# One layer of a hybrid DeltaNet and retention backbone on eight cores: the squares of keys and queries summed from two bf16 parts

## The chip, the cores and the metric

The kernel runs on all 8 cores of one Trainium2 chip. Each core works on one half of the latent sequence of one of four batches (a core of an odd number gets its sequence reversed), and no core waits for another. The metric is the time in microseconds of the slowest core. A profile is one execution, shown for its slowest core. The engines are PE (TensorE, with its weight loads shown apart as PEld), DVE (VectorE), ACT (ScalarE), POOL (GpSimd) and SP (SyncE, which here only issues DMAs).

## The reference

The layer normalises its input, projects it, runs two groups of heads over context and latent tokens, projects back and ends with a SwiGLU. The change touches one step of the first group, the gated DeltaNet of four heads:

```python
def l2_normalize(t):
    return t * lax.rsqrt(jnp.sum(t * t, axis=-1, keepdims=True) + NORM_EPS)
...
    qkv_a = jnp.concatenate([short_conv(qkv_a[:, :CTX_LEN], cw), short_conv(qkv_a[:, CTX_LEN:], cw)], axis=1)
    q, k, v = [t.reshape(b, tl, N_HEADS_GDN, HEAD_DIM) for t in jnp.split(qkv_a, 3, axis=-1)]
    q = l2_normalize(q) * (HEAD_DIM ** -0.5)
    k = l2_normalize(k)
...
    diff = G[..., :, None] - G[..., None, :]
    decay = jnp.where(incl, jnp.exp(jnp.where(incl, diff, 0.0)), 0.0)
    A = jnp.where(strict, jnp.einsum('nbhid,nbhjd->nbhij', kb, kc) * decay, 0.0)
```

So each key and each query of 128 numbers needs the sum of its squares. The matrix of exponents, `decay`, is the other thing that the change touches.

## The kernel before

**Stages.** A core first makes the modulation and the normed input (to about 152 us of the profile), then the keys, queries and values of head 0 (to 231), then runs the scan of the four heads in turn (to about 945), then retention (to 1419) and the output projection with the SwiGLU (to the end). All instructions are written out by hand in one fixed order for each engine; semaphores tie the engines together. A helper records each operation, so most rows of the profile have the line of a helper (L106 is any matmul, L121 any tensor_tensor) and are told apart by the names of their tiles.

**The scan's order.** The scan is a list of slots (`gdn_plan`). A group is two chunks of 128 tokens in one of two directions; 26 groups make a head, and a new group starts every third slot. A group passes ten stages, one a slot: exponents (stage 0, made by PE and ACT into `Dec`), the scores (1), the start of the triangular inversion (2), its levels, in which PE multiplies, ACT copies to `Xs`, PE multiplies again and DVE merges into a ring of `yT` (3 to 8), and the last product (9). So three or four groups are under way at a time. Beside them, a step of the recurrence runs in each slot.

**The next head's keys, queries and values** are made in the same slots, one block of 512 tokens every three slots: projection in slots 0 and 1 (`pe_next_proj`), the short convolution at the end of slot 2 (`pe_next_conv`), its SiLU in slot 0 of the next three (ACT `th`, then DVE into `kT`, `qT` or `yT`), the squares on POOL right behind it (`pool_sq` into `ksq`), and in slot 2 the sum of the squares on PE (`pe_post`): for each 128 tokens one matmul with the squares as weights and a column of ones as the moving operand. ACT copies the result to `ssb`. Keys make nine blocks (the first of 256 tokens) and queries four, so thirteen blocks a head, and 50 of these matmuls. Head 0 does it before the scan (with two buffers), heads 1 to 3 within the scan of the head before them. Four of the blocks' rounds also carry the output gate of a head (`pe_z`, more matmuls with `wqk`), those with gates in slots 25, 31, 37 and 43. Rounds early in the scans of heads 1 and 2 carry the closing work of the head before (`ysc` on DVE, its transposes on PE).

**POOL in the scan.** In slot 0 its order is: the squares, a sum of outputs where there is one (`pool_output`), and a copy of four identities into the ring for the group that starts (`eye`, the rows COPY yT<-idb). In slot 2 it scales the keys (`Ks`, then yT<-ktg,ekp). PE's stage 2 (rows with Mn and idb) waits for `eye`, and stands right ahead of `pe_post` in PE's order, which waits for the squares (`sq_ok`) and for ACT's copy of the projection of a later block (`u_ok`).

**Dec** holds four matrices of exponents in fp32; group N uses place N % 4. ACT writes it in slot 0 and DVE reads it in slot 1 of the same three.

Of the kernel before, what the change touches and what calls it, by code (L numbers as in the profile page):

```python
# [7 lines left out]
BF16 = mybir.dt.bfloat16  # L8
U8 = mybir.dt.uint8
AF = mybir.ActivationFunctionType  # L10
ALU = mybir.AluOpType
# [193 lines left out]
def build():  # L205
# [20 lines left out]
    def sig(name):  # L226
        return Signal(top.enter_context(nc.semaphore(name)))

    def SB(stack, name, shape, dt):
        return stack.enter_context(nc.sbuf_tensor(name, list(shape), dt))  # L230

    with top:
# [16 lines left out]
        ones_f = cb(CB_ONES)  # L249
# [59 lines left out]
        vF = [SB(esD, "vF", [128, 512], BF16)[:], Mn[:, 0:2].rearrange("p a g x -> p (a g x)"), Mn[:, 2:4].rearrange("p a g x -> p (a g x)")]  # L309
        ksq = [SB(esD, "ksq", [128, 512], F32)[:], Dec[:, 0:2].rearrange("p a g x -> p (a g x)")]  # L310

        adr = [t[:].rearrange("p c x -> p (c x)")[:, 0:4096].bitcast(F32).rearrange("p (k x) -> p k x", x=256) for t in (kT[0], vtok[0])]
        row3 = yT[:, 3, :].bitcast(F32)
        brow = [row3[:, i * 256:(i + 1) * 256] for i in range(2)]; mrow2 = [row3[0:2, (2 + i) * 256:(3 + i) * 256] for i in range(2)]
# [54 lines left out]
        rstd = sig("rstd"); xn = sig("xn"); xnT = sig("xnT"); hTa = sig("hTa"); hTd = sig("hTd")  # L369
        d_wab = sig("d_wab"); gate_pe = sig("gate_pe"); gate_act = sig("gate_act"); gate_dve = sig("gate_dve")  # L370
        d_wqk = [sig("d_wqk%d" % i) for i in range(4)]; diag_ok = sig("diag_ok"); proj = sig("proj"); u_ok = sig("u_ok")
        conv = sig("conv"); th_ok = sig("th_ok"); silu = sig("silu"); sq_ok = sig("sq_ok"); ssp = sig("ssp"); ss_ok = sig("ss_ok"); trp = sig("trp"); tok = sig("tok"); lnk_ok = sig("lnk_ok")
        rsum = sig("rsum"); rsp = sig("rsp"); rrow = sig("rrow"); ekp_ok = sig("ekp_ok"); zp = sig("zp"); zth = sig("zth"); z_ok = sig("z_ok")
        eye = sig("eye"); ktg_ok = sig("ktg_ok"); ks_ok = sig("ks_ok"); kpp_ok = sig("kpp_ok"); decp = sig("decp"); dec = sig("dec"); kkp = sig("kkp"); m_ok = sig("m_ok"); qk_ok = sig("qk_ok")
        xp = sig("xp"); x_ok = sig("x_ok"); edp = sig("edp"); inv = sig("inv"); wtp = sig("wtp"); wt_ok = sig("wt_ok")
# [75 lines left out]
        def fl(ap):  # L451
            return ap.rearrange("p g x -> p (g x)")
# [170 lines left out]
        def pe_post(pe, h, x):  # L623

            w, b, t, n = pb[x]
            c0 = t // 128
            bk = 6 if h else 4 + x % 2
            if w == "v":
                pe.wait_ge(*silu.at(h, x))
            if h and x + 2 < NPB:  # L630
                pe.wait_ge(*u_ok.at(h, x + 2))
            back = 1 if h else 2
            if x >= back and is_conv(x - back):
                pe.wait_ge(*post_done(x - back).at(h, x - back))
            if x >= back + 1 and is_conv(x - back - 1):
                pe.wait_ge(*post_done(x - back - 1).at(h, x - back - 1))
            if w != "v":
                pe.wait_ge(*sq_ok.at(h, x))
                for j in range(n // 128):
                    m = pe.matmul(banks[bk][:, j:j + 1], ksq[0 if h else x % 2][:, j * 128:(j + 1) * 128], ones_f[:, 0:1])  # L640
                m.then_inc(*ssp.up((h, x)))
            else:
                for j in range(n // 128):
                    m = pe.transpose(bank16(bk)[:, j * 128:(j + 1) * 128], vF[0 if h else b % 3][:, j * 128:(j + 1) * 128], idb[:])
                m.then_inc(*trp.up((h, x)))
# [758 lines left out]
        def act_first(act, N, k):  # L1404
            t, r = N % 4, N % 6
            bk = banks[t]
            if k == 0:
                act.wait_ge(*decp.at(N))
                act.activation(fl(Dec[:, t]), bk[:, 0:256], AF.Exp).then_inc(*dec.up(N))
            elif 3 <= k <= 8:  # L1410
                act.wait_ge(*xp.at(N, k - 1))
                act.copy(fl(Xs[:, t]), bk[:, 0:256]).then_inc(*x_ok.up((N, k - 1)))
            elif k == 9:
                act.wait_ge(*wtp.at(N))
                act.copy(fl(WT[r]), bk[:, 0:256]).then_inc(*wt_ok.up(N))
# [146 lines left out]
        def dve_program(dve):  # L1562
# [62 lines left out]
            dve.tensor_scalar(neG[:], eG[:], -1.0, None, ALU.mult).then_inc(*gate_dve.up("neG"))  # L1625
            dve.wait_ge(*gate_dve.at("neG"))
            dve.wait_ge(*gate_act.at("eGl"))
            dve_gdn(dve)
            end_of(dve, 2)

# [178 lines left out]
        def dve_scores(dve, N, g):  # L1809

            t, r = N % 4, N % 6
            bk = banks[t]
            if N < 4:
                dve.wait_ge(*trp.at(0, VL))
            dve.wait_ge(*kkp.at(N))
            dve.scalar_tensor_tensor(fl(Mn[:, t]), bk[:, 256:512], -1.0, fl(Dec[:, t]), ALU.mult, ALU.mult).then_inc(*m_ok.up(N))

        def dve_readout(dve, N, g):
            t, r = N % 4, N % 6
            bk = banks[t]  # L1820
            if g["full"]:
                if N >= 6:
                    S = used[N - 6]
                    if [a for a in steps[S % NST] if a["own"]]:
                        dve.wait_ge(*op.at(S))
                dve.tensor_tensor(fl(qkr[:, r]), bk[:, 0:256], fl(Dec[:, t]), ALU.mult).then_inc(*qk_ok.up(N))

        def dve_merge(dve, N, g, l):
            t, r, d = N % 4, N % 6, g["d"]
# [259 lines left out]
        def pool_sq(pool, h, x):  # L2089
            w, b, t, n = pb[x]  # L2090
            if w == "v":
                return
            pool.wait_ge(*silu.at(h, x))
            back = 1 if h else 2
            src = fl(kT[h % 2][:])[:, t:t + n] if w == "k" else fl(qT[h % 2][:])[:, t - CTX:t - CTX + n]
            pool.tensor_tensor(ksq[0 if h else x % 2][:, 0:n], src, src, ALU.mult).then_inc(*sq_ok.up((h, x)))

        def pool_output(pool, sl):
            if sl["o"]:
# [285 lines left out]
```

## Time and profile before

| | us |
|---|---|
| three runs: median (lowest, highest) | 1855.26 (1853.11, 1988.49) |
| the profiled execution, whole | 1853.26 |
| its span, core 0, the slowest | 1851.6 |
| the other cores' spans | 1827.7 to 1848.7 |
| busy on core 0: PE | 1585.3 (86%) |
| DVE, ACT, POOL | 1012.4, 889.7, 559.7 |

The profiled execution takes 1.7 us more than its span. Its time is 2.0 us under the median of the three runs. The page names PE's matmuls as the largest share of the chain that ended last. The granted clock of TensorE is a mean of 0.934 on core 0; in the scan it is 1.0 from 231 to 940 us. A timeline row has its start in us, its length in us, and in brackets the idle time just ahead of it with what ended it; rows of one form that follow each other are merged (x8 is eight of them), and the length is then from the first start to the last end. An fp32 matmul shows as two weight loads and two matmuls.

### The profile page before, as it was taken

To read this page: it belongs to the slowest core of one execution; us is meant where nothing else is said; L and a number is where in the kernel's file an instruction comes from. 1 tells how busy PE (TensorE), PEld (TensorE's weight loads), DVE (VectorE), ACT (ScalarE), POOL (GpSimd) and SP (SyncE) were. 2 spreads that over 40 slices of the span, in tenths; PEclk is the share of its full clock that TensorE was granted. 3 is DMA by queue.
4 is the path that set the end of the run, shared out by engine and by line. 5 is a ranking of instruction groups with operands and counts; after the bars stand their busy time and mean duration, and the time that the engine had idled before them with its cause. 6 is when DMAs were issued, how large, how long until landed. Compare 5 with 4: busy or idle time off the path is not lost. (4 is left out here: it accounts for less than half of the span.)

```text
span 1851.6 us, 35510 instructions; the slowest of 8 cores (1827.7 to 1851.6 us)
## 1 busy us (share of the span) xinstructions
PE 1585.3 (86%) x14022; PEld 1005.4 (54%) x14174; DVE 1012.4 (55%) x2653; ACT 889.7 (48%) x2265; POOL 559.7 (30%) x766
## 2 busy tenths in 40 slices
PE   6448999999998999899948967962788999999998
PEld 1434567667765766556727856851343444444443
DVE  0432367887798879766743684575345232232212
ACT  2743466777677667644561472372333233242211
POOL 0011243354425333322234665663011011021110
PEclk9558999999999999999968997995899999999999
DMA  9750100100100000233313101004899599498591
GB/s 289 215 120 1 18 2 8 13 8 2 19 2 8 2 8 2 85 100 104 104 20 54 24 1 24 1 1 130 184 201 209 128 114 137 114 119 121 92 124 46
DMA packets 156628, 136.66 MB, mean 74 GB/s; under 512 B 22320, under 2 KB 139824, under 8 KB 156464
## 3 DMA queue, kind: packets, MB, share of 16 engines
q0 software_dynamic: 118816, 55.68, 25.1%
q1 hardware_dynamic: 37648, 78.70, 13.3%
q8 instruction: 114, 1.87, 0.4%
q14 instruction: 50, 0.41, 0.1%
HBM read 181.65 MB, written 8.39 MB: 103 GB/s over the span
## 5 line engine op out<-in xcount | busy, mean ns | idle before, releaser
L137 DVE CAST_PREDICATED yT<-lm,bank 128x256 bf16<-128x256 uint8 (+1 forms) x728 | 281.7, 409 | 124.6 <-PE bank L106 120.8
L106 PE MATMUL bank<-yT,wst 128*128 128x512 bf16 x1380 | 311.6, 383 | 14.6 <-DMA wst<-w_fi 11.1
L106 PEld LDWEIGHTS bank<-yT,wst 128*128 128x128 bf16 x1408 | 138.2, 99 | 181.5 <-issue 16.3
L115 ACT CAST Xs<-bank 128x256 bf16<-128x256 f32 x624 | 206.7, 377 | 45.3 <-PE bank L106 42.4
L146 POOL DMA_DIRECT2D wst<-w_fi x88 | 77.9, 891 | 438.2 <-PE bank L106 432.0
L106 PE MATMUL bank<-hT,wqk 128*128 128x512 bf16 (+2 forms) x677 | 188.1, 366 | 3.0 <-ACT Lrow L115 1.2
L121 DVE TENSOR_TENSOR aT<-bank,sg 128x512 bf16<-128x512 f32 x88 | 60.9, 692 | 227.6 <-PE bank L106 192.4
L106 PEld LDWEIGHTS bank<-yT,Xs 128*128 128x128 bf16 x1248 | 103.0, 97 | 134.4 <-ACT Xs L115 86.2
L106 PE MATMUL bank<-yT,Xs 128*128 128x64 bf16 x1248 | 155.1, 195 | 20.0 <-ACT Xs L115 16.9
L106 PE MATMUL bank<-yT,Mn 128*128 128x128 bf16 x1248 | 157.3, 221 | 10.8 <-DVE yT L137 1.7
L112 ACT ACTIVATE sg<-bank 128x512 bf16<-128x512 f32 x88 | 52.5, 597 | 226.5 <-PE bank L106 226.3
L121 POOL TENSOR_TENSOR Ks<-ktg,neG 128x256 bf16<-128x256 bf16 x104 | 63.8, 614 | 313.3 <-DVE ktg L118 308.5
L106 PE MATMUL bank<-wfo,aT 128*128 128x512 bf16 x690 | 151.9, 379 | 0.7
L106 PE MATMUL bank<-rwk,hT 128*128 128x256 bf16 x1088 | 129.0, 279 | 17.7 <-DMA rwk<-w_in 17.7
L106 PE MATMUL bank<-Xs,yT 128*128 128x64 bf16 x1040 | 129.9, 193 | 0.0
L106 PEld LDWEIGHTS bank<-rwk,hT 128*128 128x128 bf16 x1088 | 107.8, 100 | 32.3 <-DMA rwk<-w_in 17.9
L115 ACT CAST yT<-bank 128x256 bf16<-128x256 f32 (+2 forms) x188 | 86.7, 461 | 74.4 <-PE bank L106 68.2
L112 ACT ACTIVATE fsq<-x 128x1024 bf16<-128x1024 f32 x32 | 33.7, 1054 | 172.3 <-DVE x L121 172.3
L106 PEld LDWEIGHTS bank<-yT,Mn 128*128 128x128 bf16 x1248 | 87.4, 98 | 50.5 <-DVE yT L137 32.4
L106 PEld LDWEIGHTS bank<-wfo,aT 128*128 128x128 bf16 x704 | 68.9, 98 | 83.1
L121 DVE TENSOR_TENSOR rts<-bank,cs_sb 128x256 f32<-128x256 f32 x200 | 70.8, 417 | 60.8 <-PE bank L106 54.1
L112 ACT ACT_TABLE_LOAD x74 | 94.9, 1283 | 8.6 <-PE bank L106 6.3
(243 smaller groups left out, 3358.9 us busy)
## 6 DMA issues: line engine op xcount, KB each, us to landing
wst<-w_fi POOLq DMA_DIRECT2D x88, 512.0 KB, 9.9
xt<-xs SPq DMA_DIRECT2D x34, 512.0 KB, 6.9
ob<-w_fo SPq DMA_DIRECT2D x22, 512.0 KB, 8.4
kT<-ada_w SPq DMA_DIRECT2D x8, 1024.0 KB, 5.1
vtok<-ada_w SPq DMA_DIRECT2D x8, 1024.0 KB, 5.2
x<-xo SPq DMA_DIRECT2D x16, 512.0 KB, 9.9
out<-ob SPq DMA_DIRECT2D x16, 512.0 KB, 2.9
adw<-ada_w SPq DMA_DIRECT2D x2, 2048.0 KB, 13.7
```

What stands on the lines that cost most here:

```text
L106: return self.carry(self.real.matmul(out, lhsT, rhs, start=start, stop=stop)) if self.real else Nothing()
L112: return self.carry(self.real.activation(out, in_, func, **kw)) if self.real else Nothing()
L115: return self.carry(self.real.copy(out, in_)) if self.real else Nothing()
L121: return self.carry(self.real.tensor_tensor(out, a, b, op)) if self.real else Nothing()
L137: return self.carry(self.real.copy_predicated(out, mask, data)) if self.real else Nothing()
L146: return self.real.dma_start(out=out, in_=in_)
```

## The change

The fp32 squares are still made on POOL, in `ksq`. For heads 1 to 3, POOL then casts them to bf16 (`sqh`) and takes the difference of the squares and that cast, also in bf16 (`sql`). Each of the two waits for the instruction ahead of it on the same engine. PE sums both parts: two bf16 matmuls into one column where one fp32 matmul stood. A column of ones in bf16 (`onb`) is made once on DVE. The two parts take the place of two of the four matrices of `Dec`, so group N now uses place N % 2. Head 0 is as it was.

```diff
+        sqb = Dec[:, 2:4].rearrange("p a g x -> p (a g x)").bitcast(BF16)
+        sqh, sql = sqb[:, 0:512], sqb[:, 512:1024]
+        onb = SB(esD, "onb", [128, 2], BF16)
...
             if w != "v":
                 pe.wait_ge(*sq_ok.at(h, x))
                 for j in range(n // 128):
-                    m = pe.matmul(banks[bk][:, j:j + 1], ksq[0 if h else x % 2][:, j * 128:(j + 1) * 128], ones_f[:, 0:1])
+                    if h:
+                        pe.matmul(banks[bk][:, j:j + 1], sqh[:, j * 128:(j + 1) * 128], onb[:, 0:1], True, False)
+                        m = pe.matmul(banks[bk][:, j:j + 1], sql[:, j * 128:(j + 1) * 128], onb[:, 0:1], False, True)
+                    else:
+                        m = pe.matmul(banks[bk][:, j:j + 1], ksq[x % 2][:, j * 128:(j + 1) * 128], ones_f[:, 0:1])
                 m.then_inc(*ssp.up((h, x)))
...
-                act.activation(fl(Dec[:, t]), bk[:, 0:256], AF.Exp).then_inc(*dec.up(N))
+                act.activation(fl(Dec[:, N % 2]), bk[:, 0:256], AF.Exp).then_inc(*dec.up(N))
...
+            dve.tensor_copy(onb[:], ones_f[:, 0:2])
...
             src = fl(kT[h % 2][:])[:, t:t + n] if w == "k" else fl(qT[h % 2][:])[:, t - CTX:t - CTX + n]
-            pool.tensor_tensor(ksq[0 if h else x % 2][:, 0:n], src, src, ALU.mult).then_inc(*sq_ok.up((h, x)))
+            if h == 0:
+                pool.tensor_tensor(ksq[x % 2][:, 0:n], src, src, ALU.mult).then_inc(*sq_ok.up((h, x)))
+                return
+            pool.tensor_tensor(ksq[0][:, 0:n], src, src, ALU.mult).then_inc(*sqf_ok.up((h, x)))
+            pool.wait_ge(*sqf_ok.at(h, x))
+            pool.tensor_copy(sqh[:, 0:n], ksq[0][:, 0:n]).then_inc(*sqh_ok.up((h, x)))
+            pool.wait_ge(*sqh_ok.at(h, x))
+            pool.tensor_tensor(sql[:, 0:n], ksq[0][:, 0:n], sqh[:, 0:n], ALU.subtract).then_inc(*sq_ok.up((h, x)))
```

DVE's two reads of `Dec` (the scores and the readout) change from place t to N % 2 in the same way.

POOL's order, one round of a key block in the scan of head 0 (`yT<-idb` is the copy of identities, `kT` the new keys). Before:

```order
L121 TENSOR_TENSOR ksq<-kT 128x512 [waits silu]
L118 COPY yT<-idb 128x512
L121 TENSOR_TENSOR Ks<-ktg,neG 128x256 [waits ktg_ok]
L121 TENSOR_TENSOR yT<-ktg,ekp 128x256
L121 TENSOR_TENSOR ksq<-kT 128x512 [waits silu]
```

and now:

```order
L121 TENSOR_TENSOR ksq<-kT 128x512 [waits silu]
L118 CAST Dec<-ksq 128x512 [waits sqf_ok]
L121 TENSOR_TENSOR Dec<-ksq,Dec 128x512 [waits sqh_ok]
L118 COPY yT<-idb 128x512
L121 TENSOR_TENSOR Ks<-ktg,neG 128x256 [waits ktg_ok]
L121 TENSOR_TENSOR yT<-ktg,ekp 128x256
L121 TENSOR_TENSOR ksq<-kT 128x512 [waits silu]
```

The copy of identities stood one instruction behind the new keys, and now stands three behind them, two of which wait for the one ahead.

PE's order in slot 2 of such a round (Mn with idb is stage 2). Before:

```order
L106 MATMUL bank<-Xs,yT 128x64
L106 MATMUL bank<-Mn,idb 128x64 [waits eye,qk_ok]
L106 MATMUL bank<-idb,Mn 128x64
L109 MATMUL bank<-idb,kT 128x128 x2
L106 MATMUL bank<-cstf,ksq 128x1 [waits u_ok,sq_ok]
L106 MATMUL bank<-cstf,ksq 128x1 x3
L106 MATMUL bank<-yT,Mn 128x128 [waits inv]
```

and now:

```order
L106 MATMUL bank<-Mn,idb 128x64 [waits eye,qk_ok]
L106 MATMUL bank<-idb,Mn 128x64
L109 MATMUL bank<-idb,kT 128x128 x2
L106 MATMUL bank<-onb,Dec 128x1 [waits u_ok,sq_ok]
L106 MATMUL bank<-onb,Dec 128x1 x7
L106 MATMUL bank<-yT,Mn 128x128 [waits inv]
```

Four fp32 matmuls became eight bf16 ones in the same place; stage 2, with its wait for the identities, still stands ahead of them.

## Rows read from the trace of the kernel before

**Rows 1.** Busy us by stretch, core 0: stretch, PE, PEld, DVE, ACT, POOL, clock.
```profile
231.00:328.00 97.00, 92.56 (x1169) 69.94 (x1189) 69.98 (x199) 61.20 (x173) 39.88 (x59) 1.00 0.04 5
...
405.00:505.00 100.00, 95.23 (x1223) 72.25 (x1238) 77.50 (x232) 70.93 (x208) 42.55 (x64) 1.00 0.04 5
...
582.00:679.00 97.00, 92.64 (x1191) 70.56 (x1208) 76.19 (x228) 67.94 (x196) 38.75 (x59) 1.00 0.01 2
```

**Rows 2.** Instructions of tile ksq, 231 to 679 us: ns min/median/max, first and last start.
```profile
L106 PE MATMUL bank<-cstf,ksq x300: 222/250/250, 239.5 to 676.9; 128*128 128x1 f32 x150
L121 POOL TENSOR_TENSOR ksq<-kT x27: 613/1041/1042, 236.5 to 642.9; 128x512 f32<-128x512 bf16 x24, 128x256 f32<-128x256 bf16 x3
```

**Rows 3.** Timeline of POOL and PEld, a plain round (start, length in us).
```profile
256.11 1.04 POOL L121 TENSOR_TENSOR ksq<-kT 128x512 f32<-128x512 bf16 x1 [1.99 <-DVE kT L131]
257.09 0.61 POOL L118 COPY yT<-idb 128x512 bf16<-128x512 bf16 x1
...
258.40 0.10 PEld L106 LDWEIGHTS bank<-Mn,idb 128*128 128x128 bf16 x1
258.43 0.10 PEld L106 LDWEIGHTS bank<-idb,Mn 128*128 128x128 bf16 x1
...
258.95 0.97 PEld L106 LDWEIGHTS bank<-cstf,ksq 128*128 128x128 f32 x8 [0.30 <-issue]
259.76 0.32 PEld L106 LDWEIGHTS bank<-yT,Mn 128*128 128x128 bf16 x4
```

**Rows 4.** Timeline of POOL and PEld, a round with closing work.
```profile
433.02 0.61 POOL L118 COPY yT<-idb 128x512 bf16<-128x512 bf16 x1
...
433.77 0.10 PEld L106 LDWEIGHTS bank<-Mn,idb 128*128 128x128 bf16 x1
...
435.07 0.32 PEld L106 LDWEIGHTS bank<-yT,Mn 128*128 128x128 bf16 x4
```

**Rows 5.** Timeline of POOL and PEld, the last round but one of a head.
```profile
490.95 0.61 POOL L118 COPY yT<-idb 128x512 bf16<-128x512 bf16 x1
...
492.18 0.10 PEld L106 LDWEIGHTS bank<-Mn,idb 128*128 128x128 bf16 x1
...
493.19 0.18 PEld L106 LDWEIGHTS bank<-yb,qkr 128*128 128x128 bf16 x1
```

**Rows 6.** Timeline of POOL and PEld, a round with an output gate.
```profile
277.44 0.61 POOL L118 COPY yT<-idb 128x512 bf16<-128x512 bf16 x1
...
280.33 0.10 PEld L106 LDWEIGHTS bank<-Mn,idb 128*128 128x128 bf16 x1
...
280.54 0.97 PEld L106 LDWEIGHTS bank<-cstf,ksq 128*128 128x128 f32 x8
281.35 0.18 PEld L106 LDWEIGHTS bank<-yb,qkr 128*128 128x128 bf16 x1
```

**Rows 7.** Timeline of POOL in retention: kd waits for kn, made just before.
```profile
989.98 1.41 POOL L121 TENSOR_TENSOR kn<-rts 128x256 bf16<-128x256 f32 x2
991.47 1.04 POOL L121 TENSOR_TENSOR kd<-kn,kfs 128x512 bf16<-128x512 bf16 x1
```

**Rows 8.** POOL by form: busy us, mean ns, idle before.
```profile
L118 POOL COPY yT<-idb 128x512 bf16<-128x512 bf16 x104 | 63.6, 611 | 0.0
...
L121 POOL TENSOR_TENSOR vring<-of,rzs 128x512 bf16<-128x512 f32 x16 | 18.5, 1156 | 19.5 <-DVE of L128 19.5
```

**Rows 9.** Timeline of DVE in the plain round, merges.
```profile
256.49 0.78 DVE L137 CAST_PREDICATED yT<-lm,bank 128x256 bf16<-128x256 uint8 x2 [0.46 <-PE bank L106]
...
258.97 0.76 DVE L137 CAST_PREDICATED yT<-lm,bank 128x256 bf16<-128x256 uint8 x2
```

**Rows 10.** Timeline of PE at the scan's start.
```profile
225.88 0.38 PE L109 MATMUL bank<-idb,Mn 128*128 128x128 bf16 x4 [1.27 <-DVE Mn L131]
227.14 0.22 PE L106 MATMUL bank<-oh,Rrow 102*128 102x128 bf16 x1 [0.87 <-DVE vtok L121]
```

**Rows 11.** Busy us by stretch, core 0, right behind it.
```profile
227.30:230.70 3.40, 3.40 (x28) 2.57 (x25) 0.86 (x3) 0.76 (x2) 0.91 (x2) 0.50 0.02 5
```

More of the change, by code:

```diff
@@ L371, in build @@
         d_wqk = [sig("d_wqk%d" % i) for i in range(4)]; diag_ok = sig("diag_ok"); proj = sig("proj"); u_ok = sig("u_ok")
-        conv = sig("conv"); th_ok = sig("th_ok"); silu = sig("silu"); sq_ok = sig("sq_ok"); ssp = sig("ssp"); ss_ok = sig("ss_ok"); trp = sig("trp"); tok = sig("tok"); lnk_ok = sig("lnk_ok")
+        conv = sig("conv"); th_ok = sig("th_ok"); silu = sig("silu"); sq_ok = sig("sq_ok"); sqf_ok = sig("sqf_ok"); sqh_ok = sig("sqh_ok"); ssp = sig("ssp"); ss_ok = sig("ss_ok"); trp = sig("trp"); tok = sig("tok"); lnk_ok = sig("lnk_ok")
         rsum = sig("rsum"); rsp = sig("rsp"); rrow = sig("rrow"); ekp_ok = sig("ekp_ok"); zp = sig("zp"); zth = sig("zth"); z_ok = sig("z_ok")
@@ L1815, in dve_scores @@
             dve.wait_ge(*kkp.at(N))
-            dve.scalar_tensor_tensor(fl(Mn[:, t]), bk[:, 256:512], -1.0, fl(Dec[:, t]), ALU.mult, ALU.mult).then_inc(*m_ok.up(N))
+            dve.scalar_tensor_tensor(fl(Mn[:, t]), bk[:, 256:512], -1.0, fl(Dec[:, N % 2]), ALU.mult, ALU.mult).then_inc(*m_ok.up(N))
         def dve_readout(dve, N, g):
@@ L1825, in dve_readout @@
                         dve.wait_ge(*op.at(S))
-                dve.tensor_tensor(fl(qkr[:, r]), bk[:, 0:256], fl(Dec[:, t]), ALU.mult).then_inc(*qk_ok.up(N))
+                dve.tensor_tensor(fl(qkr[:, r]), bk[:, 0:256], fl(Dec[:, N % 2]), ALU.mult).then_inc(*qk_ok.up(N))
         def dve_merge(dve, N, g, l):
```

## The prediction

> **What bounds the kernel now.** I began with the stretches, since the change acts in only three of them: the scans of heads 0, 1 and 2, in which the next head's squares are summed. There PE is busy 92.6 of 97, 95.2 of 100 and 92.6 of 97 us at the full granted clock, while POOL is busy about 40 [rows 1]. So time taken from PE can shorten the run, and time added to POOL costs only where somebody waits for POOL. The view by tile gives the size of what is replaced: 300 records of fp32 matmuls, two for each of 150, behind 39 squares on POOL, of which this row shows the 27 of keys in `kT` (24 of 512 tokens at 1.04 us, 3 of 256 at 0.61) [rows 2]. The timeline then shows who waits. In each round POOL makes squares and then the copy of identities; PE comes to stage 2, which needs that copy, and right behind it to the sums. The reader should look at the time between the copy's end and PE's start of stage 2: in a plain round the copy ends at 257.70 and stage 2 starts at 258.40, a slack of 0.70 us [rows 3]. It is 0.14 in a round with closing work (433.63 to 433.77), where PE already waits for the copy [rows 4], 0.62 (491.56 to 492.18) in the last round but one [rows 5], and 2.28 (278.05 to 280.33) beside an output gate [rows 6].
>
> **What PE gains.** Eight fp32 passes hold PE's weight loads from 280.54 to the next load at 281.35: 0.81 us [rows 6]. bf16 weights of 128x128 with a moving operand of 64 columns follow each other in 0.03 us (258.40, 258.43) [rows 3]; the nearest row for one column, and I take it, so eight cost 0.24. The bounds are 0.02 and the 0.10 of a fp32 pass. The gain is 0.57 us a round of 512 tokens, 36 of them, and half of it in the three of 256: 21 us if nothing else moved. A second gain hides in the stall below: between stage 2 and the sums PE now spends 0.55 us in the plain round (258.40 to 258.95, waiting for ACT's `yT` copy) where the gate round needs 0.21 (280.33 to 280.54) [rows 3, 6]. A late stage 2 finds that copy done.
>
> **What the longer POOL chain costs.** The copy of identities starts 0.98 us behind the squares' start (256.11, 257.09) [rows 3]. Now: squares 1.04; a wait for its own result, 0.08, as between kn, which ends at 991.39, and kd at 991.47 [rows 7]; the cast, which has no row, between the one-operand copy of the same size, 0.61, and the two-operand form with an fp32 input, 1.16 [rows 8]; I take 0.61, since it too reads one operand and writes bf16; again 0.08; the difference, as the two-operand form from fp32, 1.16 [rows 8], less 0.06 by which two unlinked rows overlap [rows 3]. That is 1.12 + 0.69 + 1.10 = 2.91, so the copy comes 1.93 us later, at 1.65 if the difference costs the 1.04 of the squares and the cast half a copy, at 2.5 with the dear cast. PE is released 0.14 us behind the copy's end [rows 4].
>
> **Kind by kind**, each at its example's values. The new time from stage 2 to what follows the sums is 0.21 + 0.24 = 0.45 us.
> - Eight rounds with closing work (four in each of the scans of heads 1 and 2): stage 2 comes 1.93 us later, and 1.30 us (433.77 to 435.07) become 0.45 [rows 4]. Net +1.08 each: +8.6.
> - Thirteen plain rounds: stage 2 comes 1.93 + 0.14 - 0.70 = 1.37 later; 1.36 us (258.40 to 259.76) become 0.45 [rows 3]. Net +0.46 each: +6.0.
> - Three last but one: 1.93 + 0.14 - 0.62 = 1.45 later; 1.01 (492.18 to 493.19) become 0.45 [rows 5]. Net +0.89: +2.7.
> - Twelve gate rounds: 1.93 + 0.14 is under 2.28, no stall. The gain is 0.57 at most [rows 6]; a DVE merge that stage 5 needs can hold part, and the gate round at a head's end has some 0.4 less slack. I take -0.45 each: -5.4.
> - Three of 256 tokens: chain and gain are both about half, nothing.
>
> The sum is +11.9 us. All of PE's later work in the round hangs on PE, ACT and DVE in turn, and their copies and merges start when PE delivers, so I let it shift whole. The scaling of keys on POOL comes up to 0.5 us later and is used seven slots on; POOL gets 1.9 us more in rounds of 6.5 to 8 us of which it fills some 40% [rows 1], so it does not become full. The one cast for `onb` and the two places of `Dec` cost nothing: a matrix is written in slot 0 and read in slot 1 of the same three, and the next use of its place is six slots on.
>
> **DVE beside POOL.** Two merges take 0.78 us while POOL squares and 0.76 while POOL is idle [rows 9]: I charge 0. The Trainium skill, GPSIMD Engine Reference, Specifications, speaks against this change: POOL shares its SBUF interfaces with DVE, and they contend where DVE has two SBUF inputs or runs a two-port mode. By that rule the closing rounds, whose `ysc` reads two SBUF operands, would be slower still; the merges, which take one operand from PSUM, agree with the row.
>
> **The clock.** The longer stalls may cost clock. On core 0 PE idled 1.27 and 0.87 us, and for the next 3.4 us the granted clock was 0.5, the 1.2 GHz level [rows 10, 11]; elsewhere in the three stretches it is 1.00 with idle times well below a microsecond [rows 1]. The eleven rounds with stalls of 1.45 to 1.93 us come near that. A fall costs at most half of 3.4 us, 1.7. I take a third of the eleven: about 4 falls at 1 us net, +4 us; the bounds are 0 and 19.
>
> **The time.** 1853.3 of the profiled execution + 12 + 4 = 1869. The median of the runs stands 2.0 us higher, so I predict 1871 us, 0.9% slower, which by 2% (37 us, about what a measurement of this kernel can tell from no change) is no change.
>
> **Rivals.**
> - *POOL's chain is covered, and PE's gain is left.* All 36 rounds gain 0.57: -21 us, 1834. For it speaks that PE is the fullest engine; against it the slack of 0.14 to 0.70 in 24 of 39 rounds, which is less than even the copy's 0.61 plus the squares' 1.04 would add. Chance 0.05; some of it is rounds that catch up where I let the shift stand.
> - *The POOL chain is longer than priced.* In 24 rounds every 0.1 us more costs 2.4 us, and beyond 0.2 more the gate rounds join, 3.6 us. With the cast at 1.16: 24 x 0.55 = 13, and 12 x 0.34 = 4 in the gate rounds, so +33 with the clock: 1888. It passes 2% where the chain is some 0.7 us longer than I have it. For it: no cast from fp32 on POOL is in the trace. Chance 0.10, most of it inside the range.
> - *The clock falls in most stalled rounds.* This is the case that is slower by over 2%. If 20 of the 24 stalls bring a half clock for 3.4 us at 1.7 us each, +34 and +12: 1901. It decides from 15 falls on (25 us + 12 = 37). For it: idle times of this size stood ahead of the fall in the trace [rows 10, 11]. Against it: PE's density between the stalls is high. Chance 0.08.
> - *The bf16 pairs cost as much as fp32 passes*, 0.10 each: then the gain is gone, +21, 1892. The 0.03 spacing speaks against it. Chance 0.02.
> - The forecast, all kinds at about their prices with few falls of the clock: 0.75.
>
> **Range and chances.** The low end takes the chain at 1.65 (-0.28 x 24 = -7), no fall of the clock (-4) and the gate rounds' full gain with some recovery (-7): 1853. The high end takes the dear cast, or the forecast with a dozen falls: 1891. Faster by over 2%: 0.01, since even the whole gain is 21 us. Slower by over 2%: 0.11, from the clock and the far end of the chain's price and the pairs'. Within: 0.88.
>
> **What would show it.** In the profile after: rows CAST Dec<-ksq near 0.61 us and Dec<-ksq,Dec near 1.16 us on POOL; the copy of identities 2.9 us behind the squares; in 24 rounds a PE row of stage 2 with 1.4 to 1.9 us of idle ahead of it, released by POOL yT, and none in gate rounds; the sums at some 0.03 us a pair; the three stretches of rows 1 longer by about 16 us in sum, a little less in the first, and everything behind 679 us shifted alike. The prediction is wrong if the cast or the difference costs well over its row, if half-clock stretches stand behind most stalls, if the eight bf16 pairs take near 0.8 us, or if the rounds' period does not follow stage 2.

## The result and the profile after

The changed kernel takes 1.0083 times as long as the kernel before, with a 95% interval of 1.0059 to 1.0108: about 15 us more, near 1870. It is a loss, well measured, and smaller than the 2% bound. (Three of its five runs fell into executions in which one die has a lower clock, so their plain median, 1964.63, says nothing, and the other two, 1868.70 and 1870.34, are compared.)

The profiled run took 1870.34 us. From the trace of each core I took the time from one block's squares on POOL to the next one's (a round), and then the median over the eight cores:

| kind of round | how many | before | after | change | forecast |
|---|---|---|---|---|---|
| plain | 13 | 6.54 to 6.84 | 7.03 to 7.11 | +0.26 to +0.29 in ten, up to +0.49 | +0.46 |
| with closing work | 8 | 6.15 to 8.77 | 7.09 to 10.05 | +0.93 to +1.15 in six, +1.65 and +1.28 in the first of each scan | +1.08 |
| last but one | 3 | 6.48 | 7.09 | +0.61 | +0.89 |
| output gate, inside | 9 | 8.11 | 8.11 | 0.00 | -0.45 |
| 256 tokens | 3 | 6.45, 6.53 | 6.13, 6.48 | -0.32, -0.06, -0.05 | 0 |

The three gate rounds that end a head lie in the stretches between heads; the two stretches between squares that hold the first two of them became about 0.5 us shorter (89.3 to 88.8 on the fastest core). The 36 rounds together take 257.7 us before and 272.7 after (means of the cores). If for each round the fastest core is taken, which leaves out most of what the clock does, it is 257.3 and 270.3.

The three stretches by windows, about from the first squares of a head to just past its last. The columns are those of rows 1. After, core 6:

```profile
237.37:333.50 96.13, 82.03 (x1122) 59.95 (x1138) 68.11 (x192) 59.47 (x172) 59.94 (x81) 0.98 0.04 5
415.32:515.30 99.98, 83.30 (x1151) 60.96 (x1166) 73.45 (x215) 66.31 (x191) 61.67 (x85) 0.98 0.04 4
596.23:696.30 100.07, 84.83 (x1146) 61.51 (x1161) 73.29 (x215) 66.06 (x190) 60.38 (x83) 0.97 0.01 2
```

and the same stretches before, core 0:

```profile
236.46:329.00 92.54, 88.25 (x1121) 67.12 (x1137) 67.50 (x192) 59.71 (x172) 38.33 (x56) 1.00 0.04 5
410.24:505.00 94.76, 90.11 (x1153) 68.59 (x1169) 72.67 (x216) 66.41 (x191) 40.03 (x59) 1.00 0.04 5
585.76:681.00 95.24, 90.30 (x1153) 68.54 (x1169) 72.63 (x216) 66.47 (x191) 38.38 (x57) 1.00 0.01 2
```

PE has 5.5 to 6.8 us less work in each (88.25 became 82.03 in the first), and the stretches are 3.6, 5.2 and 4.8 us longer. The mean granted clock went from 1.00 to 0.97 or 0.98. POOL rose from 38 to 60 us of 96: not full, yet experiments 1 and 3 below show that its chain is the cause. The list of PE's waits (after, 225 to 690 us: us, times, longest) says who is late:

```profile
PE bank L106 <- POOL yT L118: 31.0, 25, 1.8
PE bank L106 <- ACT Xs L115: 8.4, 23, 0.6
PE bank L106 <- DVE zs L131: 6.2, 9, 0.7
```

The first and the third were not in this list before; there ACT's Xs led with 11.3 us in 28 waits. POOL yT L118 is the copy of identities. Timelines of POOL and PEld in a plain round (after, core 6), the answer to rows 3:

```profile
257.57 1.04 POOL L121 TENSOR_TENSOR ksq<-kT 128x512 f32<-128x512 bf16 x1 [1.41 <-DVE kT L131]
258.68 0.61 POOL L118 CAST Dec<-ksq 128x512 bf16<-128x512 f32 x1
259.36 1.15 POOL L121 TENSOR_TENSOR Dec<-ksq,Dec 128x512 bf16<-128x512 f32 x1
260.46 0.61 POOL L118 COPY yT<-idb 128x512 bf16<-128x512 bf16 x1
...
261.19 0.10 PEld L106 LDWEIGHTS bank<-Mn,idb 128*128 128x128 bf16 x1 [1.25 <-issue]
...
261.39 0.30 PEld L106 LDWEIGHTS bank<-onb,Dec 128*128 128x128 bf16 x8
261.62 0.23 PEld L106 LDWEIGHTS bank<-yT,Mn 128*128 128x128 bf16 x4
```

The copy starts 2.89 us behind the squares (260.46 - 257.57), where it was 0.98. It ends at 261.07, and stage 2 starts 0.12 later. The eight sums then take 0.23 us (261.39 to 261.62) instead of 0.81.

The gate round is where PE should only have gained. PEld and DVE, after, core 6:

```profile
282.68 0.10 PEld L106 LDWEIGHTS bank<-Mn,idb 128*128 128x128 bf16 x1
...
282.88 0.30 PEld L106 LDWEIGHTS bank<-onb,Dec 128*128 128x128 bf16 x8
...
282.90 0.45 DVE L137 CAST_PREDICATED yT<-lm,bank 128x256 bf16<-128x256 uint8 x1 [0.55 <-PE bank L106]
...
283.14 0.38 PEld L106 LDWEIGHTS bank<-yT,Mn 128*128 128x128 bf16 x4
...
283.41 0.69 DVE L131 SCALAR_TENSOR_TENSOR zs<-th,bank 128x512 bf16<-128x512 f32 x1
...
284.15 0.33 PEld L106 LDWEIGHTS bank<-yT,g 128*128 128x128 bf16 x3 [0.64 <-DVE zs L131]
```

and before, core 0 (the sums there are in rows 6):

```profile
281.07 0.69 DVE L131 SCALAR_TENSOR_TENSOR zs<-th,bank 128x512 bf16<-128x512 f32 x1
...
281.81 0.33 PEld L106 LDWEIGHTS bank<-yT,g 128*128 128x128 bf16 x3
```

`zs` is DVE's product of the output gate, read from the PSUM bank into which the next head's convolution (yT,g) then writes. From stage 2 to the start of zs it is 0.73 us after (283.41 - 282.68) and 0.74 before (281.07 - 280.33), and zs takes 0.69 in both. The convolution's first load starts 0.05 us behind the end of zs both times (281.76 and 281.81 before, 284.10 and 284.15 after). So the convolution hung on zs already before the change (experiment 9 gives 0.09 us a round for it), by so little that the list shows no wait. PE's 0.57 us came off in front of a wall, and turned into 0.64 us of waiting.

### The profile page after: what moved, and what is told of

Same layout as the page of the kernel before. It is cut to its first block and busy times, and to the rows that moved or that the text cites. A ratio compares the mean times of both kernels' runs of the same rounds, so it can differ in the third digit from the quotient of the medians.

```text
span 1868.6 us, 35589 instructions; the slowest of 8 cores (1840.2 to 1868.6 us)
## 1 busy us (share of the span) xinstructions
PE 1569.7 (84%) x14022; PEld 985.6 (53%) x14174; DVE 1015.4 (54%) x2654; ACT 888.6 (48%) x2265; POOL 625.8 (33%) x844
## 5 line engine op out<-in xcount | busy, mean ns | idle before, releaser
L106 PE MATMUL bank<-yT,g 128*128 128x512 bf16 (+2 forms) x357 | 96.5, 385 | 8.2 <-DVE zs L131 6.2
```

The source lines that it names most:

```text
L106: return self.carry(self.real.matmul(out, lhsT, rhs, start=start, stop=stop)) if self.real else Nothing()
```

## The experiments

The theory: three separate things make up the time. (A) POOL's longer chain delays the identities and stops PE in 24 rounds. (B) The cheaper sums give PE time back only where nothing else holds what follows. (C) Stops bring falls of the clock (stretches of 3.4 us, at times 6.8, in which the granted clock is 0.5). The rivals: the two places of `Dec`, POOL's load itself (a slower DVE), or the exact pair's price on PE. Ratios are to the kernel before, with their 95% intervals. It was run again beside them, with medians of 1853.09 us (experiments 1 to 4), 1856.79 (5 to 8) and 1858.90 (11 and 12), so between experiments the ratios are to be compared and not the microseconds.

**1. The chain alone: the old fp32 sums, the new work on POOL.**

```diff
-                    if h:
-                        pe.matmul(banks[bk][:, j:j + 1], sqh[:, ...], onb[:, 0:1], True, False)
-                        m = pe.matmul(banks[bk][:, j:j + 1], sql[:, ...], onb[:, 0:1], False, True)
+                    m = pe.matmul(banks[bk][:, j:j + 1], ksq[0 if h else x % 2][:, ...], ones_f[:, 0:1])
```

> The changed kernel, but the sums are made by the old fp32 matmuls from the fp32 squares; the longer POOL chain, its place ahead of the copy of identities and the two places of Dec stay. Theory A (the loss is the late copy of identities, the gain is in the sums): a plain round gets longer by 1.33 less the 0.35 for which PE waited on ACT anyway, about 1.0 us, a closing round by 1.6, a last but one by 1.4, a gate round by nothing: 13 + 13 + 4 = +30 us, and the clock falls at more of the longer stalls, +5 to +8, so about 1890 us against 1855. Theory B (PE's cheaper sums were worth nothing, and the whole loss is the chain): the same time as the changed kernel, about +15 us, 1870.

Measured: 1897.61 us, 1.0255 (1.0227 to 1.0282). Undisturbed by the clock, the 36 rounds are 31 us longer (288.1 for 257.3); with it, 44 (301.5). Per core 10 to 15 falls of the clock lie in these rounds, 46.5 us at the lower level. The clock was expected to cost 5 to 8 us, and costs 13. Five of the nine gate rounds inside the heads stay within 0.01 us of 8.11, the others grow by 0.11 to 0.44. PEld in a plain round, and by the window the fall of the clock behind it (core 6):

```profile
257.41 0.10 PEld L106 LDWEIGHTS bank<-Mn,idb 128*128 128x128 bf16 x1 [1.26 <-issue]
...
257.62 0.97 PEld L106 LDWEIGHTS bank<-cstf,ksq 128*128 128x128 f32 x8
258.43 0.32 PEld L106 LDWEIGHTS bank<-yT,Mn 128*128 128x128 bf16 x4
```

```profile
259.40:262.80 3.40, 3.18 (x23) 2.29 (x23) 1.40 (x3) 1.37 (x5) 0.86 (x2) 0.50 0.02 5
```

Eight fp32 passes hold the loads for 0.81 us behind the same stop. So A is real and by itself costs more than the whole result; behind a stop the cheap sums pay in full (+0.93 in a plain round here, +0.27 in the changed kernel: 0.66). Of the 29 us between the rounds of the two kernels (301.5 and 272.7), 18 are there undisturbed (288.1 and 270.3) and 11 come with the falls of the clock.

**2. PE's part alone: squares made once in bf16, the eight bf16 matmuls kept (each with a column of 0.5).**

```diff
-            pool.tensor_tensor(ksq[0][:, 0:n], src, src, ALU.mult).then_inc(*sqf_ok.up((h, x)))
-            ...
-            pool.tensor_tensor(sql[:, 0:n], ksq[0][:, 0:n], sqh[:, 0:n], ALU.subtract).then_inc(*sq_ok.up((h, x)))
+            pool.tensor_tensor(sqh[:, 0:n], src, src, ALU.mult).then_inc(*sq_ok.up((h, x)))
```

> The other half alone: POOL makes the squares once, straight to bf16 (this leaves out the second part, so the sums are less exact), in the place and at the length of before, and PE sums them with the same eight bf16 matmuls a round, the column of ones holding 0.5. Theory A (PE's gain is real only where nothing else holds the round: beside a gate the convolution waits for DVE's gate product, in plain rounds stage 5 waits for a DVE merge): gate rounds that have a convolution 0.00, plain rounds -0.1 to -0.2, closing rounds -0.2 to -0.3, the last two rounds of a head -0.5: about -8 us, 1847. Rival (PE sets the pace in every round): -0.57 in all 36 rounds, -21 us, 1834.

Measured: 1842.99 us, 0.9957 (0.9941 to 0.9974). Plain rounds -0.17 to -0.34 (-0.23 typical), but for the first two with -0.68 and -0.52; closing rounds 0.00 to -0.37; gate rounds 0.00, and the last but one too, where -0.5 was expected; the 36 rounds -6.8 us. POOL is gone from PE's waits, and DVE's zs is there with 4.2 us in 9. The pairs' price is no issue, but only some 40% of the 0.57 us comes through in a typical plain round, and nothing in the twelve others named.

**3. The exact pair, with the copy of identities ahead of the squares in POOL's order.**

```diff
-            if h < 3 and 0 <= i - 2 < NPB and is_conv(i - 2):
-                pool_sq(pool, h + 1, i - 2)
-            pool_output(pool, sl)
             for N, hh, g, k in sl["live"]:
             ...
+            if h < 3 and 0 <= i - 2 < NPB and is_conv(i - 2):
+                pool_sq(pool, h + 1, i - 2)
+            pool_output(pool, sl)
```

> The changed kernel with one move: in slot 0 POOL makes the copy of identities ahead of the squares instead of behind the chain. Theory A: PE's stage 2 no longer waits; what it waits for is the end of the chain at the sums, 2.3 + 0.6 us behind the squares' start, against 2.84 before, with the sums 0.57 shorter: plain -0.1, closing +0.2, last two of a head 0 to -0.5, gate 0: 0 us in all within 4, 1855, and the falls of the clock that came with the change are gone. Rival (the cost is not the place of the copy but POOL's added work itself, by contention with DVE or the waits of a longer chain): the time stays near that of the changed kernel, +15 us, 1870.

Measured: 1849.40 us, 0.9979 (0.9969 to 0.9989). It computes what the changed kernel does, and is faster than both. Its waits of PE, 225 to 690 us:

```profile
PE bank L106 <- ACT Xs L115: 11.8, 26, 2.0
PE bank L106 <- POOL Dec L121: 8.8, 20, 0.8
PE bank L106 <- DVE zs L131: 6.2, 9, 0.7
```

The 31 us behind the identities are gone. The sums now wait for the difference itself (POOL Dec), 8.8 us in 20, and this costs a plain round next to nothing: -0.23, as in the second experiment, where no such wait is. In the 36 rounds together it only breaks even (257.9 us against 257.7); the two stretches between heads are some 0.9 us shorter each (88.8 for 89.7 in the mean). What was expected of the closing rounds and of the clock did not come. One loss is left in the first two rounds with closing work of each scan (+1.41 and +0.75 us, +1.28 and +1.36, where +0.2 was expected). And 15 falls of the clock on eight cores are left, all in the first closing round of a scan; the kernel before has 2 and the changed one 23. Timelines of POOL, ACT and PE in the very first, core 6:

```profile
414.40 0.46 POOL L121 TENSOR_TENSOR oacc<-oacc,otmp 128x128 f32<-128x128 f32 x1
...
414.89 0.31 ACT L112 ACTIVATE junk<-oacc 128x128 bf16<-128x128 f32 x1 [0.98 <-POOL oacc L121]
...
415.31 1.28 ACT L112 ACT_TABLE_LOAD   x1
...
417.23 0.65 ACT L115 CAST Xs<-bank 128x256 bf16<-128x256 f32 x2
...
417.66 0.23 PE L106 MATMUL bank<-yT,Xs 128*128 128x64 bf16 x2 [1.91 <-ACT Xs L115]
```

The last sum of a head's outputs (oacc) stands behind the 2.9 us of squares, ACT waits for it, loads a table and only then makes the Xs for which PE has waited 1.91 us; a stretch at half the clock begins at 418.97. The falls are not the whole of it: the one core without a fall in this round has 9.43 us for 8.26. A version with `pool_output` too ahead of the squares wasn't tried.

**4. The two places of `Dec` alone, in the kernel before.**

```diff
-                act.activation(fl(Dec[:, t]), bk[:, 0:256], AF.Exp).then_inc(*dec.up(N))
+                act.activation(fl(Dec[:, N % 2]), bk[:, 0:256], AF.Exp).then_inc(*dec.up(N))
```

(and the two reads on DVE)

> The kernel before with only the two places of Dec in the scan instead of four. Both theories: no difference, 1855 within 2 us, since a matrix is read in the slot behind the one in which it is written. If the two places cost anything, ACT's rows of Dec would show a wait, and the time would be some us longer.

Measured: 1852.76 us, 1.0005 (0.9992 to 1.0017); every round 0.00. They cost nothing.

**5. The identities first, in the kernel before.** The edit of the third experiment, on the old code.

> The kernel before with one move, POOL's copy of identities ahead of the squares. Theory A (in the eight closing rounds PE waited for this copy, elsewhere it did not): the squares end half a microsecond later, which the plain rounds' 1.8 us of slack at the sums cover; closing rounds get shorter by some 0.1 to 0.3 us, where DVE's closing work does not hold them: -1 to 0 us, 1853. Rival (the place of the copy is worth something by itself, so what the moved copy gave the changed kernel says nothing of the chain): -5 us or more.

Measured: 1855.48 us, 0.9996 (0.9984 to 1.0007). None of the eight closing rounds got shorter (0.00 in four, +0.09 in the first of each scan, +0.30 and +0.35 in the second). So the order by itself gives nothing; it is worth 1% only beside the longer chain. The run also corrects a reading. POOL and PEld in the closing round that answers to rows 4 (core 3):

```profile
431.40 0.61 POOL L118 COPY yT<-idb 128x512 bf16<-128x512 bf16 x1
433.62 1.04 POOL L121 TENSOR_TENSOR ksq<-kT 128x512 f32<-128x512 bf16 x1 [1.61 <-DVE kT L131]
...
435.35 0.10 PEld L106 LDWEIGHTS bank<-Mn,idb 128*128 128x128 bf16 x1
```

The copy is done 3.3 us before stage 2 starts, and stage 2 starts 1.73 us behind the squares, as in the kernel before (433.77 - 432.04, the squares' start there). So PE did not wait for the copy in the closing rounds before the change.

**6. One bf16 part and one matmul for each column, with the identities first.**

```diff
-                        pe.matmul(banks[bk][:, j:j + 1], sqh[:, ...], onb[:, 0:1], True, False)
-                        m = pe.matmul(banks[bk][:, j:j + 1], sqh[:, ...], onb[:, 0:1], False, True)
+                        m = pe.matmul(banks[bk][:, j:j + 1], sqh[:, ...], onb[:, 0:1])
```

> Squares once, in bf16 (the second part is left out), four bf16 matmuls a round, the copy of identities first. Theory A: as the run with bf16 squares and eight matmuls, which gave 0.9957; the four matmuls fewer are worth 0.12 us of PE a round, of which a DVE merge hides about all in plain rounds and DVE's gate product in gate rounds; -9 us in all, 1844. Rival (PE's instruction stream sets the pace): a further 39 x 0.12 = 5 us less, 1840.

Measured: 0.9958 (0.9939 to 0.9976), 1845.97 us in the profiled run; rounds 251.6 us against 250.9 in the second experiment. The 0.7 us more lie in the first two closing rounds of each scan, as in experiment 5; a typical plain round is 6.60 us in both. Four matmuls fewer are worth nothing that can be seen: something else sets the round.

**7 and 8. Can the gate rounds be freed?** The gates' matmuls earlier in PE's order and their ACT work ahead of the next projection's, on the exact kernel of experiment 3 and on the one-part kernel of 6.

```diff
-            pe_gates(pe, sl, (1,))
+            pe_gates(pe, sl, (1, 2, 3))
...
-            pe_gates(pe, sl, (2, 3))
...
-            if h < 3 and i < NPB:
-                act_u(act, h + 1, i)
             if s in ZG:
                 act_z(act, h, s)
+            if h < 3 and i < NPB:
+                act_u(act, h + 1, i)
```

> The changed kernel with the copy of identities first, and the last two matmul groups of an output gate made some 1.2 us earlier in PE's slot 1, its tanh on ACT ahead of the copy of the projection. Theory A (in the nine gate rounds with a convolution PE waits for DVE's gate product, which is why PE's gain did not show there): those rounds get shorter than 8.11 us by 0.3 to 0.5: -3 to -5 us against the copy-first run (0.9979), so about 1846. Rival (the gate rounds' 8.11 us come from something else, a DVE merge or PE's own work): no change, 1850.

> All three together: one bf16 square (the second part is left out), copy of identities first, gates earlier. Theory A: -9 for the sums, -3 to -5 for the gates: about 1841. Rival (each of the two releases the same wait, or the earlier gate delays the inversion levels behind it): no better than the one without the gate's move, 1844.

Measured: 1853.80 us, 0.9989 (0.9962 to 1.0016), and 1849.01 us, 0.9964 (0.9940 to 0.9989); gate rounds +0.03 in the first. PE and DVE in a gate round of the first (PEld, DVE, core 2):

```profile
273.06 0.77 DVE L137 CAST_PREDICATED yT<-lm,bank 128x256 bf16<-128x256 uint8 x2 [0.77 <-PE bank L106]
...
273.73 0.68 DVE L131 SCALAR_TENSOR_TENSOR zs<-th,bank 128x512 bf16<-128x512 f32 x1
...
273.93 0.26 PEld L106 LDWEIGHTS bank<-yT,Mn 128*128 128x128 bf16 x4
274.46 0.33 PEld L106 LDWEIGHTS bank<-yT,g 128*128 128x128 bf16 x3 [0.27 <-DVE zs L131]
```

zs starts at 273.73 and not earlier, since it stands behind two merges in DVE's order, for which DVE itself waited 0.77 us on PE. The level whose results they merge now stands behind the gates in PE's order. So the reordering seems to have moved the wall instead of removing it, which is argued from the order and not tested.

**9 and 10. The wall made small: DVE's gate product on 16 of 512 columns, in the kernel before and in that of experiment 3.**

```diff
-            dve.scalar_tensor_tensor(fl(zs[:, 4 * g:4 * g + 4, :]), th[0], 1.0, (banks[7] if h < 3 else banks[6])[:, :], ...)
+            dve.scalar_tensor_tensor(zs[:, 4 * g, 0:16], th[0][:, 0:16], 1.0, (banks[7] if h < 3 else banks[6])[:, 0:16], ...)
```

> The kernel before with DVE's gate product cut from 512 to 16 columns a gate (it leaves out most of the gate's values; PE's gate matmuls and ACT's tanh stay), and one memset of zs ahead of the scan. In the nine gate rounds with a convolution PE starts the convolution 0.05 us behind the end of this product, both before and after the change. Theory A (the product's end holds those rounds): before, the work ahead of the convolution on PE ends only some 0.15 us earlier than the product, so the 8.11 us become about 7.95: -1.5 us in all. Rival (something else makes 8.11 us): no change of those rounds.

> The same cut of DVE's gate product on top of the changed kernel with the copy of identities first, where gate rounds were 8.11 us too. Theory A: here PE has the 0.57 us of the cheaper sums in hand, and nothing holds the convolution any longer, so the gate rounds become 7.3 to 7.6 us: 9 x 0.6 = -5 us against the copy-first run, of which 0.57 is the gain that the change could not show. Rival (the rounds are held by ACT's tanh, by a DVE merge or by the levels): the same cut as on the kernel before, 0 to 0.15 us a round.

Each was run twice (1856.37 and 1858.05 us, 1867.79 and 1852.16), too few to compare times, so the length of a gate round in the trace is the measure. PEld and DVE in a gate round of the second, core 7:

```profile
278.48 0.37 PEld L106 LDWEIGHTS bank<-yT,Mn 128*128 128x128 bf16 x4
...
278.75 0.17 DVE L131 SCALAR_TENSOR_TENSOR zs<-th,bank 128x16 bf16<-128x16 f32 x1
...
278.97 0.11 PEld L106 LDWEIGHTS bank<-yT,g 128*128 128x128 bf16 x2
```

| gate round, us | full gate product (0.69) | small (0.17) |
|---|---|---|
| before | 8.11 | 8.02 |
| pair, identities first | 8.11 | 7.60 |

With the product small the change gives 0.42 us a gate round (8.02 to 7.60); with it full, nothing. This settles step B in the gate rounds: the product's end held the gain. The kernel before too gets 0.09 shorter, so zs held these rounds already there. PEld in its gate round with the small product (core 7):

```profile
280.53 0.26 PEld L106 LDWEIGHTS bank<-yT,Mn 128*128 128x128 bf16 x4
280.75 0.37 PEld L106 LDWEIGHTS bank<-yT,g 128*128 128x128 bf16 x3
```

The convolution follows the level by 0.22 us where nothing holds it. With the cheap sums it follows by 0.49 (278.48 to 278.97), again 0.05 behind the end of the small zs (278.92): even the small product comes late enough to hold it, and that wait of 0.27 us covers what is missing to the 0.57.

**11 and 12. The sums behind stages 8 and 5, so that they never wait for POOL**, with the exact pair and with one part, identities first in both.

```diff
             pe_group(pe, sl, 2)
-            pe_next_post(pe, sl)
             pe_output(pe, sl)
             pe_group(pe, sl, 8)
             pe_group(pe, sl, 5)
+            pe_next_post(pe, sl)
             pe_next_conv(pe, sl, 0)
```

(and ACT's copy of the sums likewise)

> The changed kernel with all of its exact sums, the copy of identities first, and the sums (with ACT's copy of them) moved behind stages 8 and 5, just ahead of the convolution. Theory A (in the copy-first run PE waited 8.8 us in 20 places for the end of POOL's chain, at the sums): behind the two stages the chain is done, so plain rounds keep -0.2 to -0.5, closing rounds lose their +0.1 to +1.4, gate rounds stay at 8.11 under DVE's gate product, ACT's Xs copies come no later: about -6 to -8 us against the kernel before, 1847, ratio 0.996. Rival (those waits at the sums only covered waits for DVE's merges that come next): the ratio of the copy-first run, 0.998.

> The same order with one bf16 square and four matmuls a round (the second part is left out). Theory A: POOL was no longer waited for in that kernel, so the order is worth only the shorter way to the Xs copies: 0.995, 1845. Rival: the same as the kernel above, if the second part costs nothing once its chain is off PE's way.

Measured: 1865.29 us, 1.0030 (1.0009 to 1.0052), and 1856.02 us, 0.9982 (0.9966 to 0.9997). Both are worse than with the sums in their old place. PE in a plain round of the exact one (core 3, the round's squares start at 479.00):

```profile
482.06 0.23 PE L106 MATMUL bank<-yb,qkr 128*128 128x128 bf16 x1 [0.29 <-DVE Sf L131]
482.39 0.64 PE L106 MATMUL bank<-yT,Mn 128*128 128x128 bf16 x4
482.86 0.34 PE L106 MATMUL bank<-onb,Dec 128*128 128x1 bf16 x8
483.07 0.81 PE L106 MATMUL bank<-yT,g 128*128 128x512 bf16 x3
```

and the same round of experiment 3 (core 6, squares at 471.63):

```profile
474.64 0.35 PE L106 MATMUL bank<-onb,Dec 128*128 128x1 bf16 x8 [0.25 <-POOL Dec L121]
474.86 0.22 PE L106 MATMUL bank<-yb,qkr 128*128 128x128 bf16 x1
475.02 0.63 PE L106 MATMUL bank<-yT,Mn 128*128 128x128 bf16 x4
475.49 0.81 PE L106 MATMUL bank<-yT,g 128*128 128x512 bf16 x3
```

Counted from the squares, the level's matmuls (yT,Mn) start at 3.39 us in both, wherever the sums stand; with the sums out of the way PE waits 0.29 us for DVE's state Sf instead. In their old place the sums fill that gap, behind the levels they stand in the open: the convolution starts at 4.07 instead of 3.86, and the round is 6.80 instead of 6.60. It would also explain why the 0.57 us never came whole in a plain round. The stretches between heads are 1.5 us longer too (90.1 for 88.6); I did not follow that.

## Why the prediction held, and which steps didn't

The forecast was 1871 us with +12 in the rounds and +4 for the clock; 1870 came. What was forecast of the mechanism is there: PE stops for the late copy, and the cheap sums give a part of it back. That the total is closer than its parts is luck: one step missed by about 4 us, and others were too dear by about as much.

- **POOL's chain:** 2.91 us forecast, 2.89 measured. The cast, which had no row, takes 0.61 us, like the copy of its size, and the difference 1.15 to 1.16. On core 6 PE idles 0.9 to 1.4 us ahead of stage 2 in plain rounds and 1.6 to 1.8 in seven of the eight closing ones, for 1.4 to 1.9 forecast. The release of PE, 0.14 by rows 4, is 0.12; that it came so near is chance, since experiment 5 shows that rows 4 hold no wait for the copy. The low bound of the chain was added up wrongly: 1.93 less 0.12 for the difference and 0.31 for half a cast is 1.50 and not 1.65, which puts the low end of the range 3 us lower, near 1850. At the high end, a dozen falls at 1.7 us make 1887 and not 1891.
- **The sums:** 0.24 us for eight, forecast from the spacing of other bf16 matmuls [rows 3]; 0.23 measured.
- **Gate rounds, the step that missed:** "The gain is 0.57 at most ... I take -0.45 each: -5.4." Measured 0.00 in the nine inside the heads and about -0.5 in the two stretches between heads that hold a gate round with no convolution behind it, so -1.5 if the third is alike. I had looked for a merge that might hold the gain, and not at the convolution, whose bank is free only when DVE has read the gate out of it. No wait was visible there before, though the convolution already started on the end of zs. Experiments 9 and 10 show it.
- **Plain rounds:** +0.46 forecast, +0.27 in most, 3.9 us in all for 6.0. In the round of rows 3, what follows the sums came 4.05 us behind the squares (261.62 - 257.57) and had been 3.65: +0.40, since chain, release and sums each came out some hundredths cheaper. The round itself grew by 0.32. The other 0.08 is ACT's copy of the sums, behind which its Xs copies stand: it comes 0.20 us behind the load that follows the sums, and came 0.28 behind it when the last sum was fp32. "I let it shift whole" was too dear by this, as read from the traces, not tested. The last 0.05 is the example: in most plain rounds the sums stood 0.06 us later before the change than in the one that priced all thirteen.
- **Closing rounds:** +1.08 each, +8.6; measured +0.93 to +1.15 in six, +1.65 and +1.28 in the two first, 8.8 in all, falls of the clock among it: the two cores without a fall in the first of these rounds have +1.08.
- **Last but one:** +0.89 forecast, +0.61 measured.
- **The clock:** 4 falls at 1 us forecast. 2.9 a core came inside the rounds (23 on eight cores; 2 on eight before), all in the eleven rounds that the prediction names: 14 in the first closing round of a scan, 3 in the second, 6 in a last but one. The rounds' means exceed the undisturbed sum by 2.4 us, 0.4 before: about 2 us for 2.6 falls more, near 0.75 each. That the long stops bring them is not shown for each: 15 come in experiment 3, without the stops at stage 2, and the two of before lie in a first closing round too. In a closing round of core 6 PE's stage 2 starts at 425.85 behind a stop of 1.83 us, and the window from 427.1 reads:

```profile
427.10:430.50 3.40, 2.82 (x20) 1.82 (x20) 2.14 (x9) 2.80 (x8) 1.18 (x2) 0.50 0.00 0
```

So inside the rounds the undisturbed time grew by 13.0 us (forecast +17.3 without the gate rounds), the gates at the heads' ends gave back some 1.5, and the clock took 2: 13.5 of the measured 15. The rest lies between and behind the heads' rounds, where executions differ by as much.

Of the rivals, the covered chain, the dearer chain and the dear pairs are out by the rows above. The rival of many falls did not come, but experiment 1 shows how near it was: with 0.6 us more on PE behind the same stops there were 12.6 falls a core, and 13 us went with them, about 1 us each.

**DVE beside the busier POOL.** Merges in the 36 rounds have a mean of 409 ns before and after, zs 688 and 688. `ysc`, which reads two SBUF operands, is the exception. In the scans of heads 1 and 2, 25 of its 256 rows on eight cores take 0.41 to 0.69 us, where all 256 took 0.33 to 0.35 before, and POOL is at work beside each of the 25. (Both kernels have such rows in the scan of head 3, which the change leaves as it was.) DVE and POOL in the second closing round (after, core 6):

```profile
434.38 1.55 DVE L131 SCALAR_TENSOR_TENSOR ysc<-oacc,oss,zs 128x128 bf16<-128x128 f32 x4
434.59 0.68 POOL L118 COPY yT<-idb 128x512 bf16<-128x512 bf16 x1
```

and before, core 0, with POOL idle:

```profile
427.63 1.13 DVE L131 SCALAR_TENSOR_TENSOR ysc<-oacc,oss,zs 128x128 bf16<-128x128 f32 x4
```

So the slower `ysc` that the prediction named is there, and it charged 0. It costs next to nothing: all 25 are in the second closing round of a scan, and where that round holds no fall it is 7.91 to 7.97 us, while its eight `ysc` rows together take 0.24 to 0.53 us more. Experiment 3 has the same load on POOL and is faster than before, so this is not what the change costs.

## What to carry to other kernels

- Time taken from the fullest engine is worth what the next wait behind it allows. Ask in each kind of round who releases the next instruction but one: a wait of some 0.1 us shows in no list, and what is behind it swallows the whole gain.
- Work that is added to an idle engine belongs behind what others wait for in its order. The same 1.9 us on POOL cost 0.8% ahead of a copy that PE needs; behind it the kernel is 0.2% faster than before (1.0083 became 0.9979 by a move of three lines). Where the exact pair isn't needed, one bf16 part gives 0.9957.
- A small piece of work on a full engine may stand in a gap by luck; moved "out of the way", it shows its cost (experiments 11 and 12).
- A mean over many rows hides a doubling of a few: look at the longest row of a form as well as at its mean (`ysc`, 353 and 363 ns in the mean of the slowest core, 0.69 us at the longest beside POOL).

## What the runs showed of the hardware

- Stops of PE of 1.2 to 1.9 us in otherwise dense work can be followed by 3.4 us at the 1.2 GHz level. With 25 waits for the identities (core 6, 1.8 us the longest) there were about 3 falls a core, in experiment 1 with 23 waits and the same longest 12.6; so the stop's length alone does not decide.
- A DVE product of two SBUF operands (`ysc`, 128x128) took 0.34 us beside an idle POOL and up to 0.69 us beside POOL's bf16 copy; merges and zs, which read one operand from PSUM, did not change.
- Casting fp32 to bf16 on POOL (128x512) takes 0.61 us, as much as a copy from bf16, and the two-operand form from fp32 1.16 where bf16 inputs take 1.04.
- A column of ones against bf16 weights costs 0.03 us, against fp32 weights 0.10 a pass and 0.20 a matmul. The Trainium skill, TensorE: Matmul & The Clock Gate, section Weight-path perf modes, says that the fast weight load is on for full 128-wide weights unless they are fp32; the rows agree, with a mean of 191 ns for a load of ksq and 96 ns for one of its bf16 parts.
